# Two gated stages in one block, with the residual taken before it is divided by its root

## The edit

The three pairs of stages that follow each other without a mixer between them share one block. In the stage that ends, ScalarE and VectorE split x times gain, not divided by the root, chunk by chunk behind the residual; two further columns hold the shift. The first unit of the next stage multiplies this raw input with 258 columns. The squares are summed behind the first two blocks, the root is spread in the middle of the third, and VectorE multiplies the outputs of the first unit by the inverse root; the products of the shift come in as bias and scalar. From the second unit on, the input is the normalized one, made while the first unit is computed. The row of silu(c) stays from the stage before and isn't loaded again.

```diff
+class RawInput:
+
+
+
+    SUMS_COLUMN, SPREAD_COLUMN = 0, 0
+
+    def __init__(self, core, shift):
+        self.core, self.shift, self.split = core, shift, core.raw_split
+        self.ready, self.high, self.low, self.squared, self.paired, self.summed = (
+            core.event(n) for n in ("x_ready", "x_high", "x_low", "squared", "center_paired", "square_sum"))
+
+    def shift_high(self, act):
+        act.wait_ge(self.ready.sem, self.ready.at(1))
+        act.activation(self.split[:, 0, :, SEQ:RAW], self.shift.unsqueeze(2).to_broadcast([P, KC, 2]), ACT.Copy).then_inc(self.high.sem, 1)
+
+    def shift_low(self, dve):
+        dve.wait_ge(self.high.sem, self.high.at(1))
+        dve.tensor_tensor(self.split[:, 1, :, SEQ:RAW], self.shift.unsqueeze(2).to_broadcast([P, KC, 2]),
+                          self.split[:, 0, :, SEQ:RAW].bitcast(F32), ALU.subtract).then_inc(self.low.sem, 1)
+
+    def chunk_high(self, act, c):
+        core = self.core
+        act.wait_ge(self.ready.sem, self.ready.at(c + 1))
+        act.activation(self.split[:, 0, c, 0:SEQ], core.x[:, c, :], ACT.Copy, scale=core.gain[:, c:c + 1]).then_inc(self.high.sem, 1)
+
+    def chunk_low(self, dve, c):
+        core = self.core
+        dve.wait_ge(self.high.sem, self.high.at(c + 2))
+        dve.scalar_tensor_tensor(self.split[:, 1, c, 0:SEQ], core.x[:, c, :], core.gain[:, c:c + 1],
+                                 self.split[:, 0, c, 0:SEQ].bitcast(F32), ALU.mult, ALU.subtract).then_inc(self.low.sem, 1)
+
+    def square(self, act, c, ready=None):
+        act.wait_ge(self.ready.sem, self.ready.at(c + 1 if ready is None else ready))
+        act.activation(self.core.square_row(c), self.core.x[:, c, :], ACT.Square).then_inc(self.squared.sem, 1)
+
+    def add_pairs(self, pool):
+        row = self.core.square_row
+        for q in range(KC // 4):
+            pool.wait_ge(self.squared.sem, self.squared.at(2 * q + 2))
+            pool.tensor_tensor(row(2 * q), row(2 * q), row(2 * q + 1), ALU.add).then_inc(self.paired.sem, 1)
+
+    def token_sums(self, pe):
+        core, at = self.core, self.SUMS_COLUMN
+        for c in (0, 2, 4, 5, 6, 7):
+            if c < KC // 2:
+                pe.wait_ge(self.paired.sem, self.paired.at(c // 2 + 1))
+            else:
+                pe.wait_ge(self.squared.sem, self.squared.at(c + 1))
+            for t in range(2):
+                last = pe.matmul(core.psum[:, 4 + t, at:at + 1], core.square_row(c)[:, t * P:(t + 1) * P], core.const("ones")[:, 0:1],
+                                 start=(c == 0), stop=(c == KC - 1))
+        last.then_inc(self.summed.sem, self.summed.count(1))
+
+    def taken(self):
+        self.high.made += KC + 1
+        self.low.made += KC + 1
+        self.squared.made += KC
+        self.paired.made += KC // 4
...
-    after = NextNorm(core, then, core.buf(6), 0) if then else None
+    after = NextNorm(core, then, core.buf(6), 0, turn=1 if joined else 0) if then == "root" else None
+    raw_next = RawInput(core, core.mod[:, 0:KC]) if then == "raw" else None
+    raw = RawInput(core, shift) if joined else None
     next_early = 2 if next_key else 0
...
+            if ranges and not raw:
...
+            def raw_products(b, slot, k):
+
+                return three(core.psum[:, (b + 2) % 4, 0:RAW], lambda part: w_split[:, slot, part, k * P:(k + 1) * P],
+                             lambda part: raw.split[:, part, k, :], start=(k == 0), stop=(k == KC - 1))
+
+            def first_raw_products():
+
+                for b in range(2):
+                    pe.wait_ge(low.sem, low.at(b + 1))
+                for k in range(KC):
+                    pe.wait_ge(raw.low.sem, raw.low.at(k + 2))
+                    for b in range(2):
+                        last = raw_products(b, b, k)
+                        if k == KC - 1:
+                            last.then_inc(piece_used.sem, 1)
+                raw.token_sums(pe)
+                pe.wait_ge(low.sem, low.at(3))
+                for k in range(KC):
+                    if k == KC // 2:
+                        pe.wait_ge(inverse.sem, inverse.at(1))
+                        for t in range(2):
+                            last = pe.matmul(spread_out[:, t, :], core.by_token[:, 2 + t:3 + t].to_broadcast([P, P]), core.const("ident"),
+                                             start=True, stop=True)
+                        last.then_inc(root_spread.sem, root_spread.count(1))
+                    last = raw_products(2, 2, k)
+                last.then_inc(piece_used.sem, 1)
+                pe.wait_ge(low.sem, low.at(4))
+                for k in range(KC):
+                    last = raw_products(3, 0, k)
+                last.then_inc(piece_used.sem, 1)
+
+            def second_up_products():
+
+                pe.wait_ge(evacuated.sem, evacuated.at(1))
+                for b in range(2):
+                    pe.wait_ge(low.sem, low.at(up_piece(1, b) + 1))
+                for k in range(KC):
+                    pe.wait_ge(u_low.sem, u_low.at(k + 1))
+                    for b in range(2):
+                        last = three(half(1, 0)[:, b, :], lambda part: w_split[:, b + 1, part, k * P:(k + 1) * P],
+                                     lambda part: u_split[:, part, k, :], start=(k == 0 and b == 0), stop=(k == KC - 1))
+                        if k == KC - 1:
+                            last.then_inc(piece_used.sem, 1)
+                for b in range(2, 4):
+                    up_block(1, 1, b)
...
+            if raw:
+                first_raw_products()
+                second_up_products()
+            else:
+                first_up_products()
+                up_products(1, 1)
             down_products(0, 1, first_unit=True)
...
+                if raw and j == 0:
+                    act.wait_ge(evacuated.sem, evacuated.at(1))
+                    for f in range(2):
+                        last = act.activation(silu_a[0][:, f, :], silu_a[0][:, f, :], ACT.Silu, bias=raw_shift[:, f:f + 1])
+                    last.then_inc(act_done.sem, 1)
+                    return
...
+            def u_high_part(c):
+                act.wait_ge(normed_ready.sem, normed_ready.at(c + 1))
+                act.activation(u_split[:, 0, c, :], normed[:, c % 4, :], ACT.Identity, bias=shift[:, c:c + 1]).then_inc(u_high.sem, u_high.count(1))
+
+            def start_raw():
+
+                loaded(0, 0)
+                act.wait_ge(y_done.sem, y_done.at(0))
+                high_part(0, 2, 2, 2)
+                raw.square(act, KC - 1, ready=0)
+                act.wait_ge(scaled.sem, scaled.at(1))
+                act.activation(core.by_token[:, 2:4], core.by_token[:, 2:4], ACT.Sqrt).then_inc(rooted.sem, rooted.count(1))
+                high_part(0, 3, 3, 0)
+                loaded(1, 1)
+                high_part(1, 0, up_piece(1, 0), 1)
+                act.wait_ge(root_spread.sem, root_spread.at(1))
+                act.activation(core.rstd[:].rearrange("p (a t) -> p a t", a=2), spread_out, ACT.Copy).then_inc(rstd_ready.sem, rstd_ready.count(1))
+                for c in range(2):
+                    u_high_part(c)
+                high_part(1, 1, up_piece(1, 1), 2)
+                for c in range(2, KC):
+                    u_high_part(c)
+                silu(0, 1)
+                h_high_part(0, 1)
+                high_part(1, 2, up_piece(1, 2), 0)
+                if odd:
+                    load_half(0)
+                high_part(1, 3, up_piece(1, 3), 1)
+                high_part(0, 4, down_piece(1, 0), 2)
+                high_part(0, 5, down_piece(1, 1), 0)
...
+                    if b and raw_next:
+                        act.activation(core.by_token[:, 6:7], core.const("zeros")[:, 0:1], ACT.Sqrt)
...
+            if raw_next:
+                raw_next.shift_high(act)
+                raw_next.chunk_high(act, 0)
+                for c in range(1, KC):
+                    raw_next.chunk_high(act, c)
+                    raw_next.square(act, c - 1)
...
+            def normed_part(c):
+
+                dve.scalar_tensor_tensor(normed[:, c % 4, :], core.x[:, c, :], core.gain[:, c:c + 1], core.rstd[:], ALU.mult, ALU.mult)\
+                    .then_inc(normed_ready.sem, normed_ready.count(1))
+
+            def normed_low_part(c):
+
+                dve.wait_ge(u_high.sem, u_high.at(c + 1))
+                dve.scalar_tensor_tensor(u_split[:, 1, c, :], normed[:, c % 4, :], shift[:, c:c + 1], u_split[:, 0, c, :].bitcast(F32),
+                                         ALU.add, ALU.subtract).then_inc(u_low.sem, u_low.count(1))
+
+            def first_a():
+
+                dve.wait_ge(piece_used.sem, piece_used.at(2))
+                dve.tensor_copy(raw_shift[:, 0:2], core.psum[:, 2:4, SEQ])
+                dve.tensor_tensor(silu_a[0], core.psum[:, 2:4, 0:SEQ], all_rstd, ALU.mult).then_inc(evacuated.sem, evacuated.count(1))
+
+            def first_product(link):
+
```

(165 more changed lines are left out.)

## The computation

```python
for i in range(DEPTH_2):
    mod = (c_act @ ada_w[i] + ada_b[i]).reshape(bsz, N_SUB, 3, d)
    shift, scale, gate = mod[:, :, 0], mod[:, :, 1], mod[:, :, 2]
    h = adaln(x, norm_g[i, 0], shift[:, 0], scale[:, 0])
    x = x + MACARON_W * gate[:, 0, None] * swiglu(h, ffn_w_in[i, 0], ffn_w_out[i, 0])
    ...   # the mixer
    h = adaln(x, norm_g[i, 2], shift[:, 2], scale[:, 2])
    x = x + MACARON_W * gate[:, 2, None] * swiglu(h, ffn_w_in[i, 1], ffn_w_out[i, 1])
```

## Where the time went without the edit

| what | before |
|---|---|
| time, median of 3 runs | 3367.13 us (3363.56 to 3368.33) |
| profiled execution, its span | 3377.83 us, 3376.0 us |
| TensorE, VectorE, ScalarE busy | 92%, 69%, 47% of the span |
| weight piece: high part on ScalarE (L1133), low part on VectorE (L1222), mean | 1056 ns, 1223 ns |
| first join, granted TensorE clock in 1383.3 to 1390, 1390 to 1395, 1395 to 1400 us | 0.79, 0.60, 1.00 |
| first join, TensorE busy in 1405 to 1410 us | 3.62 of 5.00 us |

### One profiled run, no edit

One profiled execution on the slowest core, in us unless ns is written; L12 is line 12 of the kernel. 1 busy time (PEld: TensorE's weight loads), 2 busy tenths in 40 slices (PEclk: granted clock), 3 DMA queues, 4 the chain that ended last, 5 costly groups with the idle time before them and its releaser, 6 DMA issues. The chain is left out here.

```text
span 3376.0 us, 63243 instructions
## 1 busy us (share of the span) xinstructions
PE 3096.5 (92%) x26611; PEld 2902.5 (86%) x26611; DVE 2324.5 (69%) x3472; ACT 1589.7 (47%) x2268; POOL 134.3 (4%) x152
## 2 busy tenths in 40 slices
PE   7679999889888899999988999999899998988899
PEld 6567777689888799999976999999699998878899
DVE  6568999767776467677578477775767677664544
ACT  4437777544552344444553344444644444432443
POOL 0010000000102000000000000000000001011000
PEclk8779999989999799999986999999899999988899
DMA  9347999757510267586420376774068586300442
GB/s 379 144 175 280 369 371 365 302 228 302 207 69 4 93 251 303 214 311 262 175 114 1 145 300 256 274 300 187 38 231 310 208 310 257 115 2 8 163 177 80
DMA packets 77527, 698.87 MB, mean 207 GB/s; under 512 B 8432, under 2 KB 12528, under 8 KB 55408
## 3 DMA queue, kind: packets, MB, share of 16 engines
q1 hardware_dynamic: 30928, 525.65, 39.7%
q10 hardware_dynamic: 42912, 157.31, 12.3%
q0 software_dynamic: 3456, 12.58, 1.0%
HBM read 691.31 MB, written 4.19 MB: 206 GB/s over the span
## 5 line engine op out<-in xcount | busy, mean ns | idle before, releaser
L1222 DVE TENSOR_TENSOR w_split<-ring,w_split 128x1024 fp32r<-128x1024 f32 x513 | 626.0, 1223 | 411.6 <-ACT w_split L1133 408.2
L1133 ACT ACTIVATE w_split<-ring 128x1024 fp32r<-128x1024 f32 x513 | 540.2, 1056 | 774.3 <-PE banks L1065 586.4
L1063 PE MATMUL banks<-u_split,w_split 128*128 128x256 f32 x2816 | 806.9, 287 | 27.3 <-DVE u_split L1282 21.5
L1064 PE MATMUL banks<-u_split,w_split 128*128 128x256 f32 x2816 | 804.3, 286 | 0.0
L1065 PE MATMUL banks<-u_split,w_split 128*128 128x256 f32 x2816 | 803.9, 285 | 0.0
L1063 PEld LDWEIGHTS banks<-u_split,w_split 128*128 128x128 f32 x2816 | 548.6, 195 | 31.2 <-DVE w_split L1222 16.5
L1064 PEld LDWEIGHTS banks<-u_split,w_split 128*128 128x128 f32 x2816 | 548.7, 195 | 0.0
L1065 PEld LDWEIGHTS banks<-u_split,w_split 128*128 128x128 f32 x2816 | 548.3, 195 | 0.0
L1063 PE MATMUL banks<-h_split,w_split 128*128 128x256 f32 x1408 | 398.7, 283 | 1.8 <-DVE w_split L1222 1.8
L1064 PE MATMUL banks<-h_split,w_split 128*128 128x256 f32 x1408 | 398.4, 283 | 0.0
L1065 PE MATMUL banks<-h_split,w_split 128*128 128x256 f32 x1408 | 398.4, 283 | 0.0
(11 more groups left out here) (479 smaller groups left out, 5026.9 us busy)
## 6 DMA issues: line engine op xcount, KB each, us to landing
ring<-stream SPq DMA_DIRECT2D x155, 3072.0 KB, 10.9
bufs<-ada ACTq DMA_DIRECT2D x296, 512.0 KB, 10.6
bufs<-ada POOLq DMA_DIRECT2D x23, 512.0 KB, 6.7
bufs<-ada SPq DMA_DIRECT2D x3, 2048.0 KB, 16.2
ring<-stream SPq DMA_DIRECT2D x2, 2688.0 KB, 9.6
bufs<-c_rows SPq DMA_DIRECT2D x9, 512.0 KB, 4.6
ring<-stream SPq DMA_DIRECT2D x1, 2704.0 KB, 13.6
ring<-stream SPq DMA_DIRECT2D x1, 2176.0 KB, 8.9
```

What stands on the lines that cost most here:

```text
L1063: pe.matmul(out, w(0), x(0), start=start, stop=False, skip_group_check=True)
L1064: pe.matmul(out, w(0), x(1), start=False, stop=False, skip_group_check=True)
L1133: nc.scalar.activation(w_split[:, slot, 0, :], piece(j, b), ACT.Copy).then_inc(high.sem, 1)
L1222: e = nc.vector.tensor_tensor(w_split[:, slot, 1, :], piece(j, b), w_split[:, slot, 0, :].bitcast(F32), ALU.subtract)
```

## Timing with the edit

About level: a run takes 0.26% more time than it did.

The change made the kernel slower by a quarter of a per cent: 3378.55 us against 3369.68 us (medians of 20 runs each), ratio 1.0026 with a 95% interval of 1.0018 to 1.0035, about 8.9 us. One of the 20 runs of the kernel before took 9930.93 us; without it the median before is 3369.42 us, so the comparison doesn't hang on it.

What follows compares the result with a forecast made beforehand. TensorE was taken to bound the kernel at the three joins; 6 us gained at each start were to be lost again in one long wait, about zero a join, giving 3368 us, range 3357 to 3379.

Steps and rivals of the forecast that it cites:

- The gain at the start: At each join, barrier and root wait removed: TensorE starts 6 us earlier, its first two blocks ending near 1390, not 1397.4.
- Where it goes: After the early start: 2.84 us of sums between products, VectorE busy to about 1405, TensorE waiting from near 1406 to 1410.9.
- the sum is about zero a join: At each join the 6 us gained are lost again in one long TensorE wait; within 0.2% had chance 0.53.
- the strongest way to slower: At each join the clock falls in the 5 us gap: 3 x 2.7 us, 3375 us; slower had chance 0.25.
- queueing on VectorE: At each join, another 1 us on VectorE, on top of 1.7 us for the slow restart.

## Looking back

### Why the time rose by a quarter of a per cent

The main cause is an order in the program. At each of the three joins, where one gated stage ends and the next begins in the same block, ScalarE and VectorE split the second unit's third weight piece only after the first unit's Silu, hidden product and hidden split. TensorE, which now started the next stage 6 us earlier, then waited there, 4.27 us from start to start (3.99 us idle), started the third piece at the first join no earlier than before the change (28.1 against 27.9 us behind the last down product of the stage before), and restarted at half speed. So the gain was lost in the wait, and the restart, 1.4 to 2.6 us a join, came on top. With only the third and fourth piece split ahead of that chain, the kernel took 3365.6 us, ratio 0.9994 (0.9984 to 1.0004) to the kernel before, where the change itself has 1.0026 (1.0018 to 1.0035).

- Forecast: 3368 us, no measurable change, range 3357 to 3379, with a chance of 0.53 for a change within 0.2% and of 0.25 for slower. Measured: 3378.6 us, 8.9 us or 0.26% slower; inside the range by 0.45 us, and not the likeliest case.
- The gain at the start was right: TensorE was to start 6 us earlier (it did, 0.79 us behind the last down product instead of 7.0) and to be through two blocks some 7 us behind it (7.3 us).
- Where it goes was right: the sums between products until 9.8 us behind the last down product (9.9), VectorE busy with pieces and u until 22 us (22.5), one long wait, third piece at 27.9 us (28.1). That the wait ends with the chain of Silu, hidden product and hidden split was shown by moving one link of it: with the table load of 1.28 us moved ahead of it, by an unused Silu of one column, the third piece came 1.1 to 1.3 us earlier.
- Mis-sized: "the sum is about zero a join; the clock may fall in that wait". It fell at every join of the changed kernel, and from the third piece to the first down product TensorE took 7.3, 8.3 and 7.2 us where 48 products at full speed take 5.8: 1.4 to 2.6 us a join. With the wait filled by 30 products of zeros, the third piece started no earlier, but the first down product came 1.3 to 1.9 us earlier, and the kernel took 3371.8 us, ratio 1.0002 (0.9991 to 1.0013). This had been named only as the strongest way to slower: 1.7 us a join for the restart and 1 us for queueing on VectorE, 8 us in all. That this sum lies near the measured 8.9 us is partly luck: the restart came, the queueing did not (the third piece was 0.2 us later than forecast), and what made up for it in the trace lies behind the first down product, which the forecast left out.
- Missed: what happens behind the first down product. The modulation sums were put together behind the sixth weight piece, the requests for the next weights wait for them on ScalarE's queue, and the next unit's weight piece behind those: 0.25 us of waiting on TensorE at the first join, 2.56 us at the third, where the four requests also took 4.22 us to issue instead of 1.90. With the sums back between the pieces these waits are gone from the trace, but the kernel still took 3377.1 us, ratio 1.0021 (1.0010 to 1.0032); how much of the 8.9 us is theirs on an average run, and whether the long issue is, stays open.

The slow stretch behind the token sums is no cause. With the table load moved, the raw products ran into a slow stretch at one join; at the two others they did not, and a slow stretch came only behind them, in the first half of the second unit. The third piece started within 0.01 us of the same place at all three: the chain on ScalarE and VectorE sets that place.

The Trainium skill, "ScalarE: Activation LUTs", section "What ACT_TABLE_LOAD costs", gives about 1.28 us for the load and about 1.38 us more for a drain. Here the load took 1.28 us, the Silu started 1.30 us after it began, and taking the load out of the chain gave 1.1 to 1.3 us; no drain of that size shows.

### What to carry to other kernels

Starting the bottleneck engine earlier is worth only what the next thing it waits for moves with it: follow the new order on the helper engines to the first wait that starts no earlier than before, and take out of the chain ahead of it what doesn't depend on the chain, here one weight piece whose slot had been free for nearly 8 us. One long wait in place of several short ones can cost more than its length: here TensorE restarted at half speed behind it, 1.4 to 2.6 us each time. And an engine that both computes and requests data passes a late sum on to the weights behind it: with the weight pieces split early and the sums still late, TensorE waited 1.1 to 1.4 us in the next unit.

### What the runs showed of the hardware

- Products of zeros, into a bank that is overwritten, kept the clock up: at the first join the granted clock was 1.00 through the 4.2 us that they filled and for the 5.8 us behind it, where without them it was 0.50 from 1407.30 to 1410.20 us, behind the same wait.
- Behind a wait of 1.40 us idle (with the table load moved) and one of 1.38 us (before the change) the granted clock was 1.00; behind one of 2.90 us and all three of 3.99 us it fell. Length alone doesn't sort them: with the table load moved a wait of 1.77 us idle ahead of the second unit was followed by products 0.21 us apart at two joins, with the token sums some 8 us before it.
- The clock also fell while TensorE was busy: from 1390 to 1395 us of the changed kernel it was busy for 5.00 of 5.00 us and was granted 0.66, behind 2.6 us of token sums (24 products of one column each).
- Four requests of 512 KB from ScalarE's queue took 1.90 us to issue at the first join's next unit and 4.22 us at the third's; in the stretch traced from the first join to behind the third, 38 of 40 such groups in the changed kernel took 1.8 to 1.9 us.
